# Filter and gated convolution of a mixer in one stage, with its network and lengths moved, and cross-attention over two heads at a time

### What does this kernel compute?

```python
proj = _rmsnorm(x, mix_norm) @ w_in
q, k, v = split(silu(dwconv5(q, k, v)))          # then 4 heads of 128
q = _l2norm(q) * 128 ** -0.5 ; k = _l2norm(k)
beta = sigmoid(beta_logit) ; g = -exp(a_log) * softplus(alpha + dt_bias)
o_dn = rmsnorm(delta_rule(q, k, v, beta, g) + backwards) * silu(z)
# long convolution ("Hyena"), 512 channels
v, x1, x2 = split(dwconv3(hy_in) + bias)
hdn = sin(fr*(feats @ w1 + b1)) ; twice more with w2, w3
filt = (hdn @ wout) * exp(-t*deltas)              # 2 directions x 2 orders x 512
for o, gate in enumerate((x1, x2)):
    zz = gate * (fft_conv(zz, spectrum(filt[:, o])) + skip[o] * zz)
x = x + concat(o_dn, rmsnorm(zz)) @ w_out
```

### What does the change do?

1. **Network and lengths go to the projection.** q and k tiles are squared on ACT behind their Silu, and summed on PE after the weight slots of turns 1 and 2. Inverse lengths are small columns on DVE at tiles 13 to 15. The network's products stand between turns 3 to 6, with 128 columns instead of 64 (both halves the same), its reductions and sines at tiles 16, 20 and 24. The last sine is written once straight and once moved by a token, to the lower and upper half of one tile (`hid`). Gate values are worked out at tiles 13 to 20. The PE loops are unrolled. Masks and network inputs are loaded ahead of the ring's weights.
2. **Lengths aren't applied to q and k any more** but to columns: `beta_r`, `beta_r2` (beta times one or two inverse key lengths) replace beta in the delta rule, and the output stage multiplies mean square and inverse root by the query's lengths.
3. **One stage for filters and convolution.** The upper 64 rows of the tap weights hold the backward direction, times a constant, so that one product gives the sum and another the difference; the skip weight is added by a product with one row. One fade for both. The spectrum of order 1 is made between the forward products of order 0. The table is loaded in three parts, the fades at once.
4. **Cross-attention with two heads under way**: two banks per head hold its scores, maxima go over two token tiles at once, scores of head h+2 are issued behind the transposes of head h.

```diff
 # pair_pe: calls after(slot) behind each slot
+        if after is not None:
+            after(slot)
...
 # mixer_in, PE
-            with pe.Fori(0, 3) as i:
-                pair_pe(pe, nc, m, S, ring, i, 1, h_tile)
+            pair(1)      # pair(t): pair_pe with after(slot) = values.pe_squares of two q/k tiles
             pe.wait_ge(S.sem("ba_out"), 1)
...
+            pair(2)
+            pair(3)
+            network(0)
+            pair(4)
+            values.pe_sums(m.bank[5])
+            network(1)
+            pair(5)
+            network(2)
+            pair(6)
 # mixer_in, ACT: in finish(n)
+                    if n < 2 * HEADS:
+                        act.wait_ge(S.sem("qkv_out"), n + 1)
+                        if n >= 4:
+                            act.wait_ge(S.sem("squares_summed"), n - 3)
+                        nc.scalar.activation(sqs[:, n % 4, :], qkv_t[:, n, :], ACT.Square).then_inc(S.sem("squared"), 1)
...
+                if n in SINES:                      # (16, 20, 24)
+                    sine(SINES.index(n))
+                if n == 13:
+                    values.act_raw(m.bank[5])       # Copy, Sqrt, Sigmoid
+                if n == 14:
+                    values.act_log()                # Exp, Exp, Ln
+                if n == 20:
+                    values.act_sums(m.bank[5])      # Copy x3, Exp x3
 # mixer_in, DVE
+                if n in SINES:
+                    reduce(SINES.index(n))
+                if n == 20:
+                    values.dve_last(steps)
                 if n:
                     taps(n - 1)
+                if n == 13:
+                    values.dve_first(steps)
+                if n == 14:
+                    values.dve_lengths(steps)
+                if n == 15:
+                    values.dve_softplus(steps)
 # hyena, SP
+            for dst, src in ((w[0:HID, 0, :], io["hy_f_wout"][L][0]), (w[HID:P, 0, :], io["hy_f_wout"][L][1]),
+                             (w[0:HID, 1, :], io["hy_f_wout"][L][0]), (w[HID:P, 1, :], io["c_back"]),
+                             (skip[:, :], io["hy_skip"][L])):
+                sp.dma_start(dst, src).then_inc(S.sem("w_loaded"), 16)
 # hyena, PE
+            def taps(n):
+                o, t = n // TT, n % TT
+                if n >= 2:
+                    pe.wait_ge(S.sem("combined"), n - 1)
+                for i in range(2):
+                    bank = m.bank[4 + 2 * (n % 2) + i]
+                    last = nc.tensor.matmul(bank[:, :], hid[:, t * P:(t + 1) * P], w[:, i, o * HY:(o + 1) * HY],
+                                            start=True, stop=(t != 0))
+                    if t == 0:
+                        last = nc.tensor.matmul(bank[:, :], m.ident[0:1, :], skip[:, o * HY:(o + 1) * HY],
+                                                start=False, stop=True)
+                last.then_inc(S.sem("taps"), 1)
...
+            pe.wait_ge(S.sem("w_ready"), 1)
+            pe.wait_ge(S.sem("rows_out"), 8)
+            for n in range(2 * TT):
+                taps(n)
...
+            forward(0, 0)
+            forward(0, 1)
+            spectrum(1, 0)
+            forward(0, 2)
+            spectrum(1, 1)
+            forward(0, 3)
+            spectrum(1, 2)
+            spectrum(1, 3)
+            pe.wait_ge(S.sem("dft2"), 16)
+            pe.wait_ge(S.sem("spectrum_out"), 8)
+            backward(0)
+            pe.wait_ge(S.sem("folded"), 2)
+            for f in range(TT):
+                forward(1, f)
+            backward(1)
 # delta_out, DVE
+            lengths = gates.norm[:, 2, 0:HEADS * TT]
+            dve.wait_ge(S.sem("mean_square"), 1)
+            steps.then_wait(nc.vector.tensor_tensor(mean[:, :], m.bank[7][:, 0:16], lengths, ALU.mult))
+            nc.vector.tensor_tensor(mean[:, :], mean[:, :], lengths, ALU.mult).then_inc(S.sem("scaled_square"), 1)
...
+            steps.then_wait(nc.vector.tensor_tensor(m.rinv[:, :], m.rinv[:, :], lengths, ALU.mult))
...
-            steps.then_wait(nc.vector.memset(m.ssq[:, :], 0.0))
 # cross_attention, PE
                 scores(0)
+                scores(1)
                 for h in range(X_HEADS):
+                    pe.wait_ge(S.sem("scaled"), h + 1)
...
-                    if h + 1 < X_HEADS:
-                        scores(h + 1)
+                    if h + 2 < X_HEADS:
+                        scores(h + 2)
 # cross_attention, DVE
+                maxima(0)
+                maxima(1)
+                weights(0)
+                for h in range(X_HEADS):
+                    if h + 1 < X_HEADS:
+                        weights(h + 1)
+                    if h + 2 < X_HEADS:
+                        maxima(h + 2)
                     if h == 1:
                         out_early.split_dve(dve, S)
+                    rests(h)
```

More of the change, by code:

```diff
@@ L1274, in mixer_in @@
         ba_t = place("ba_t", [16, T])
+        sqs = place("sqs", [P, 4, T])
+        feats, w1, w23, vec = place("feats", [EMB, T]), place("w1", [EMB, P]), place("w23", [HID, 2 * P]), place("vec", [P, 4])
+        arg, turns_, layer = place("arg", [P, T]), place("turns", [P, T]), place("layer", [P, T])
         raw = m.normed
+        values = gate_values(nc, m, S, gates, L)
         def bank_of(n):
@@ L1290, in _, with pair, after, network @@
             h_tile = lambda k: (m.h_hi[:, k, :], m.h_lo[:, k, :])
-            pair_pe(pe, nc, m, S, ring, 0, 0, h_tile, first=True)
+            values.pe = pe
+            def pair(turn, first=False):
+                def after(slot):
+                    tile = 2 * (2 * turn + slot - 2)
+                    if 0 <= tile < 2 * HEADS:
+                        values.pe_squares(sqs, range(tile, tile + 2))
+                pair_pe(pe, nc, m, S, ring, turn, 0, h_tile, first=first, after=after)
+            def network(n):
+                if n:
+                    pe.wait_ge(S.sem("hidden"), n)
+                    nc.tensor.matmul(m.bank[6][:, :], w23[:, (n - 1) * P:n * P], layer[0:HID, :], start=True, stop=True)\
+                        .then_inc(S.sem("layer"), 1)
+                else:
+                    pe.wait_ge(S.sem("net_loaded"), 64)
+                    nc.tensor.matmul(m.bank[6][:, :], w1[:, :], feats[:, :], start=True, stop=True)\
+                        .then_inc(S.sem("layer"), 1)
+            pair(0, first=True)
             pe.wait_ge(S.sem("ba_split"), 1)
@@ L1321, in finish, with sine @@
                     nc.scalar.activation(z_t[:, n - 12, :], z_t[:, n - 12, :], ACT.Silu)
+            def sine(n):
+                act.wait_ge(S.sem("reduced"), n + 1)
+                if n < 2:
+                    nc.scalar.activation(layer[:, :], arg[:, :], ACT.Sin).then_inc(S.sem("hidden"), 1)
+                else:
+                    half = T // 2
+                    nc.scalar.activation(hid[0:HID, :], arg[0:HID, :], ACT.Sin)
+                    nc.scalar.activation(hid[HID:P, 1:half], arg[HID:P, half:T - 1], ACT.Sin)
+                    nc.scalar.activation(hid[HID:P, half:T], arg[HID:P, 0:half], ACT.Sin)
             for n in range(28):
@@ new lines, in spectrum @@
+            def spectrum(o, k):
+                n, (f, part) = 4 * o + k, SPEC[k]
+                if n >= 2:
+                    pe.wait_ge(S.sem("spectrum_out"), n - 1)
+                for odd in (1, 0):
+                    for t in (2 * odd, 2 * odd + 1):
+                        last = nc.tensor.matmul(m.bank[2 * (n % 2) + odd][:, :],
+                                                (lag_cos, lag_sin)[part][:, t, f * P:(f + 1) * P],
+                                                both[:, o, part, t, :], start=(t % 2 == 0), stop=(t % 2 == 1))
+                    last.then_inc(S.sem(("even_lags", "odd_lags")[odd]), 1)
@@ new lines, in forward @@
+            def forward(o, f):
+                n = o * TT + f
+                if n >= 2:
+                    pe.wait_ge(S.sem("multiplied"), n - 1)
+                for part, table_ in enumerate((plus, minus)):
+                    for t in range(2):
+                        last = nc.tensor.matmul(m.bank[4 + 2 * (n % 2) + part][:, :], table_[:, t, f * P:(f + 1) * P],
+                                                fold[:, (part + ODD[f]) % 2, t, :], start=(t == 0), stop=(t == 1))
+                last.then_inc(S.sem("forward"), 1)
@@ L2152, in keys_beta @@
                     wait("gap_signs", l, n)
-                    nc.vector.tensor_tensor(b.a[:, :, :], heads(b.ahead), over_heads(columns(gates.beta, l, n), P),
+                    nc.vector.tensor_tensor(b.a[:, :, :], heads(b.ahead), over_heads(columns(gates.beta_r2, l, n), P),
                                             ALU.mult).then_inc(sem("kk_beta", l), 1)
@@ L2188, in values_beta @@
                     wait("v_rows", l, n)
-                    nc.vector.tensor_tensor(b.v[n % 2][:, :, :], heads(b.ahead), over_heads(columns(gates.beta, l, n), P),
```

(1 more changed line is left out.)

626 lines of the change are left out of this document (277 added, 349 removed).

### What does the profiler show before the change?

How to read it: one execution, slowest core, us unless ns; L and a number is a source line. 1 busy time by engine, 2 the same in 40 slices (tenths; PEclk the granted TensorE clock), 3 DMA queues, 4 the chain that set the end, 5 groups by cost and what they waited for, 6 DMA issues and landing times. The chain is left out here.

```text
span 4325.4 us, 47298 instructions
## 1 busy us (share of the span) xinstructions
PE 4023.1 (93%) x18388; PEld 3169.6 (73%) x18388; DVE 2339.8 (54%) x3270; ACT 1407.8 (33%) x1761; POOL 4.5 (0%) x13
## 2 busy tenths in 40 slices
PE   7999987998999999998798999979988999879998
PEld 6887743897888888774398788753676888767886
DVE  5345655655334434655655534467746774536763
ACT  3322321432322332332143332234333552334541
POOL 0000000000000000000000000000000000000000
PEclk9999969999999999996899999979999999889999
DMA  3222210002222222221001222300121222212222
GB/s 121 97 86 99 83 55 0 1 16 83 97 92 93 97 97 88 89 72 54 0 1 40 87 95 85 106 30 1 69 98 68 97 88 97 89 68 98 97 86 79
DMA packets 50322, 313.42 MB, mean 72 GB/s; under 512 B 5968, under 2 KB 6608, under 8 KB 22548
## 3 DMA queue, kind: packets, MB, share of 16 engines
q1 hardware_dynamic: 50196, 311.74, 21.2%
HBM read 309.62 MB, written 2.10 MB: 72 GB/s over the span
## 5 line engine op out<-in xcount | busy, mean ns | idle before, releaser
L131 PE MATMUL bank<-hidden_hi,w_hi 128*128 128x512 f32 x2688 | 1060.6, 395 | 68.7 <-DVEq L287 51.0
L132 PE MATMUL bank<-hidden_lo,w_hi 128*128 128x512 f32 x2688 | 1053.3, 392 | 0.0
L133 PE MATMUL bank<-hidden_hi,w_lo 128*128 128x512 f32 x2688 | 1052.9, 392 | 0.0
L194 DVE TENSOR_TENSOR w_lo<-w_raw,w_hi 128x2048 fp32r<-128x2048 f32 (+1 forms) x290 | 600.4, 2071 | 387.1 <-ACT w_hi L189 371.0
L189 ACT ACTIVATE w_hi<-w_raw 128x2048 fp32r<-128x2048 f32 (+1 forms) x274 | 471.6, 1721 | 600.2 <-PE bank L133 561.4
L131 PEld LDWEIGHTS bank<-hidden_hi,w_hi 128*128 128x128 f32 x2688 | 509.4, 190 | 183.4 <-DVEq L185 66.7
L132 PEld LDWEIGHTS bank<-hidden_lo,w_hi 128*128 128x128 f32 x2688 | 509.3, 189 | 107.8 <-issue 2.4
L133 PEld LDWEIGHTS bank<-hidden_hi,w_lo 128*128 128x128 f32 x2688 | 509.0, 189 | 107.0
L131 PE MATMUL bank<-ffn_act_hi,w_hi 128*128 128x512 f32 x704 | 273.9, 389 | 0.0
L132 PE MATMUL bank<-ffn_act_lo,w_hi 128*128 128x512 f32 x704 | 273.9, 389 | 0.0
L133 PE MATMUL bank<-ffn_act_hi,w_lo 128*128 128x512 f32 x704 | 273.9, 389 | 0.0
(11 more groups left out here) (414 smaller groups left out, 5694.7 us busy)
## 6 DMA issues: line engine op xcount, KB each, us to landing
w_raw<-in_w_gu SPq DMA_DIRECT2D x132, 1024.0 KB, 4.8
w_raw<-in_w_down SPq DMA_DIRECT2D x96, 704.0 KB, 4.1
w_raw<-in_w_in SPq DMA_DIRECT2D x28, 1024.0 KB, 4.9
w_raw<-in_w_xattn SPq DMA_DIRECT2D x24, 1024.0 KB, 4.8
w_raw<-in_w_out SPq DMA_DIRECT2D x8, 1024.0 KB, 4.9
w_raw<-in_w_xattn_o SPq DMA_DIRECT2D x8, 1024.0 KB, 5.0
mix_dft<-in_c_dft SPq DMA_DIRECT2D x2, 3072.0 KB, 13.7
w_raw<-in_w_qkv SPq DMA_DIRECT2D x6, 1024.0 KB, 4.8
```

The lines of the kernel that those rows point to most:

```text
L131: nc.tensor.matmul(out, w_hi, x_hi, start=start, stop=False)
L132: nc.tensor.matmul(out, w_hi, x_lo, start=False, stop=False)
L133: return nc.tensor.matmul(out, w_lo, x_hi, start=False, stop=stop)
L194: nc.vector.tensor_tensor(self.lo[:, slot, 0:width], self.raw[:, slot, 0:width], self.hi[:, slot, 0:width].bitcast(F32), ALU.subtract)\
```

### How fast was the old version?

| | |
|---|---|
| Median of three runs | 4324.24 us |
| Profiled execution, its time | 4327.26 us |
| its span | 4325.4 us |
| PE busy | 4023.1 us (93%) |
| DVE busy | 2339.8 us (54%) |
| ACT busy | 1407.8 us (33%) |
| Mean granted TensorE clock | 0.951 of full |

### What happened to the run time?

Run time went down by 2.9%.

The changed kernel takes 4198.4 us (median of four runs, 4197.4 to 4199.6), the kernel before 4324.2 us (median of four, 4323.6 to 4329.1). The ratio is 0.9707, 95% interval 0.9690 to 0.9723. The forecast was 4183 us: the gain is 126 us where 141 were forecast.

A forecast was written before the change was run, and what follows sets the result against it. TensorE, busy 93% of 4325.4 us, bounds most of the kernel, with ladders of waits at lowered clock. 2 x (60.8 - 7.6) + 36.7 - 1.6 = 141.5 off 4327.3, less 3.0, gives 4183 us; range 4160 to 4225.

The forecast's parts named there:

- Projection, +7.6: Projection, per layer: one-column products 7.0, network products 2.6, gate sums 0.7, less 2.7 us of PE idle time.
- The second rival: Projection: one-column products cost 0.44 us there too and table loads show, +7.0 + 1.1 per layer, 4199 us; chance 0.12.
- Rows and tap weights, 10.0: Merged stage's start: folding and turning rows takes 10.0 us; tap weights load in parallel, S+9 to S+12, 3 us as bound.
- Taps, 17.1: Merged stage: 20 tap products of 0.857 us at full clock, 17.1 us; the clock is the open term.
- The page's rule that transposes don't help the clock: Taps, under the first rival: they would begin at half clock and pay 3.4 us, 4190 us.
- The first rival: Merged stage: taps stay at 1.2 GHz, 17.1 us a layer, 4217 us; chance 0.15 for half clock or much of it.
- Spectrum, mixed part, wait, backward transform, gate: 13.7, 27.4, 1.7, 13.7, 4.2: Merged stage behind the taps: 16, 32 and 16 products, a spectrum-pair wait, and DVE's unfold, gate, fold; sizes in us.
- The rest, 49.1: Merged stage from the forward products behind the gate to its end: unchanged, 49.1 us, half clock after idle time included.
- 136.9: Merged stage in all, us per layer, against 197.7 before: a saving of 60.8 us.
- The second layer's saving: Filter and convolution: the saving of 60.8 us per layer was counted for both layers.
- Delta stages: Output stage's narrow DVE operations and hand-overs: +0.8 us per layer, +1.6 for both.
- Cross-attention, 40.1 each, and 1 each for the clock: Two cross-attention stages: 40.1 us each, saving 18.6 + 20.1, less 2 us for a clock drop in the two: 36.7.

### Why was the prediction right, and where it fell short?

- **Projection, +7.6.** +9.6 and +8.1. The one-column products hold: eight take 1.71 to 1.77 us from their start to the next product, 0.21 to 0.22 each at full clock, as taken:

```profile
433.08 1.84 PE L1602 MATMUL bank<-inv_d,mixin_sqs 128*128 128x1 f32 x16
```

  The idle time that the sum set against them, 2.7 us, is what came back when they were taken out (2.45). Two things were missing. The three network products take 1.05 us each and not 0.857, 0.6 us in all: 6.9 + 3.2 + 0.7 - 2.7 is 8.1. And layer 0 has 1.6 us more: behind the second batch of one-column products and four transposes of 16 rows the clock falls with PE busy throughout. Layer 1 shows no such dip in this execution. In the run with the skip row on GpSimd it is the other way round, 0.53 from 1774.6 to 1778 at the same place of layer 1 and none in layer 0, so the dip belongs to the place and not to the layer. The stretch of layer 0:

```profile
448.00:452.00 4.00, 4.00 (x11) 3.13 (x12) 3.28 (x5) 1.83 (x4) 0.00 (x0) 0.57 0.06 20
```

  The second rival (0.44 us for a one-column product, visible table loads) is wrong: no gap of PE from 405 to 566. Two table loads did delay a split:

```profile
487.14 1.28 ACT L1573 ACT_TABLE_LOAD   x1
488.43 0.29 ACT L1573 ACTIVATE mix_norm<-bank,eps 128x32 f32<-128x32 f32 x1
...
492.17 2.29 DVE L194 TENSOR_TENSOR w_lo<-w_raw,w_hi 128x2048 fp32r<-128x2048 f32 x1 [4.17 <-ACT w_hi L189]
```

  DVE's part ended at 494.46 and PE wanted it at about 497. The load's activation starts 1.29 us after it, so the drain of the Trainium skill's page ("ScalarE: Activation LUTs", "What ACT_TABLE_LOAD costs") is again not seen.
- **Rows and tap weights, 10.0.** 10.5 and 10.8. The weights were ready at 9.0 us, inside the bound.
- **Taps, 17.1.** 18.8, the term that was mis-sized. The clock was right (1.00), the price of products with one row was not: I gave them 0.857, and with their neighbours the eight of the two skip groups cost 1.05 each.
- **Why the taps have full clock.** The text left it between the row count and what stands ahead of the taps. Both count, as the runs with 64 rows and their controls show, and the one-row products are a third: in this profiled execution they didn't lower the clock, in others they went with a dip. That the taps came out at 1.00 throughout is to that extent luck. The page's rule that transposes don't help the clock ("TensorE: Matmul & The Clock Gate", "Part 4: PE-mode transpose" in the Trainium skill) would have started the taps slow; they start at 1.00 behind nothing but transposes. The first rival (4217 us) is what the run with 64 rows did in kind: its merged stages end 15.6 and then another 16.5 us later than those of the changed kernel.
- **Spectrum, mixed part, wait, backward transform, gate: 13.7, 27.4, 1.7, 13.7, 4.2.** 13.7, 27.6, 1.5, 14.0, 4.1. **The rest, 49.1:** 47.8 and 48.7, a little of the half clock less. The stage's 138.1 against 136.9 hides two misses that partly cancel: 1.7 us more in the taps and 1.3 less here.
- **The second layer's saving.** 4.8 us short, the largest miss. In the kernel before the filter and convolution of layer 1 took 195.4 us, not the 197.7 of layer 0 that I used twice; the merged stage's 139.3 against 136.9 is the rest.
- **Delta stages.** 0.8 in layer 0, as said, 1.9 in layer 1. The 1.1 us more were not traced.
- **Cross-attention, 40.1 each, and 1 each for the clock.** 40.4 and 40.6 to the last output. The wait at head 2 is as forecast (2.7, measured 2.55), and so is the clock's drop behind it: the values take 5.13 and 5.28 us instead of 3.70, 3.0 us for both stages where 2 were set aside. The first wait (2.24 for 2.6) and the tail (1.4 for 1.7) were shorter, which covers it. What the forecast didn't have is a second drop, 1.6 us for each of the output stages behind.

### What carries over to other kernels?

Price a stage by its chain with one duration for each kind of product, but don't give a product with few rows or few columns the price of its neighbours without a row. After a rewrite, look at the granted clock in the stage behind the one that was changed: a wait that ends a stage is paid in the next. Where PE waits a few microseconds ahead of dense work, filler products are cheap to try; here two places, each of them twice in the program, gave 9.6 us.

### What was not expected of the hardware?

- Dense f32 products of 64 rows and 512 columns kept the clock they found: 1.00 over 13.7 us in one run, 0.50 over 27.5 us behind a wait in another. With 128 rows behind such a wait the clock was back within the first 5 us.
- The clock fell with PE 100% busy: with 64-row and one-row products in turn (0.50 for 30.6 us), with 128-row and one-row products in three tap phases of ten (0.50 for 7 us in one), and behind one-column products and small transposes (0.57 for 4 us in the changed kernel, 0.53 for 3.4 us in another run's second layer).
- A product of one row in between two of 128 rows takes 1.05 us, and the next one too, instead of 0.857. Products of 33 and 64 rows, each between fp32r products of 128 rows, take 1.05 us as well, but 16 products of 64 rows one after another take 0.86 each.
